# The first layer's output projection in rounded parts and remainders, over two passes of the token tiles

## The chip, the cores and the metric

The kernel runs on one core of a Trainium2 chip, in one launch. The metric is the device time of that launch in microseconds (us). PE is the TensorE matmul engine, DVE is VectorE, ACT is ScalarE, POOL is GpSimd, SP is SyncE, whose queue issues every DMA of this kernel.

## The reference

A two-layer encoder trunk over 1024 tokens of width 1024, float32:

```
hn = rms_norm(x, attn_norm)
q, k, v, gate = split(hn @ attn_w_in)           # 16 heads of 64, 4 key/value groups
o = windowed_gqa_sink(q, k, v, sink)            # |t - s| <= 128, ALiBi, a sink logit per head
x = x + (o * silu(gate)) @ attn_w_out           # the product that the change touches
hn = rms_norm(x, delta_norm)
x = x + deltanet_mixer(hn, ...)                 # bidirectional gated DeltaNet
out = rms_norm(x, final_norm)
```

## The kernel before

Everything is written for the five engines by hand, with semaphores between them. `layer0_order` writes one list of events, `AEV`, and each engine walks the list in this order and executes the events that are its own. The order of the list is therefore the order of work on every engine, and an engine that waits holds back all that stands behind it.

**Layer 0.** The 1024 tokens are 8 tiles of 128. Attention runs over steps B = 0 to 31, which are 4 head groups times 8 blocks of queries. In step B the PE makes the logits of block B (`log`, line 1691) and, for block B-1, the transposes of the probabilities (`tr`, line 1702) and the product with the values (`pv`, line 1717). The DVE masks (`mask`, line 1263), scales (`norm`, line 1282) and multiplies with the gate (`gate`, line 1291, which counts `o_done`); the ACT copies the transposes (`pTc`, line 1010) and takes the exponentials (`exp`, line 1001). Between these pieces `fill(n)` puts n items of a second stream, so that the PE has work while the chain of the attention goes through ACT and DVE. In the head groups 0 to 2 that stream is the input projection of the next group; it is computed in a split form: a float32 operand is rounded to float32r by the ACT (`rnd`, line 969), the remainder is computed by the POOL (`split`, line 884), and a product is three matmuls with float32r operands: part times part, part times remainder, remainder times part (line 1664).

**The output projection.** In steps 26 to 32 the stream is `op_items(t)`: for token tile t and each half hf of the output columns, 8 matmuls with plain float32 operands (line 1736) over j = 4 to 7, then 0 to 3, accumulate in bank 0 or 1. That is 128 products of 128x128 by 128x512. The DVE then adds the row of x (`add`, line 1300, `x1_half`). After each tile come the second layer's normalisation of the same tile: `sq` (sum of squares, ACT, line 953), `nrm` (mean on DVE line 1203, root on ACT line 956, reciprocal and scaling on DVE lines 1205 and 1206), `ntr` (two groups of four transposes on PE, line 1649), `nout` (times the norm weight, DVE, line 1217), `nhi` (rounding, ACT, line 962) and `nlo` (remainder, POOL, line 878, which counts `hn_done`). The buffer of `nout` has 4 halves in layer 0 and 3 in layer 1, so `nout` waits for an `nlo` that lies as many halves back.

**The handover.** At the end of the list `w1rnd` and `w1split` prepare the first two weight tiles of layer 1; `gl(0)` and later `gl(1)` (line 1628) compute the gate logits of the two token halves. The DVE takes up layer 1 when `hn_done` has reached 32, by a memset on line 1305 that releases the POOL's constants; a chain of small DVE operations and the memset of line 1339 stand between its two copies of gate logits (line 1320).

## Time and profile before

| what | value |
|---|---|
| median of 3 runs | 1349.49 us (1349.24 to 1351.25) |
| the profiled execution | 1347.07 us, its span 1345.3 us |
| granted TensorE clock, mean | 0.989 |
| PE busy | 1283.9 us, 95% of the span |
| DVE, ACT, POOL busy | 828.2 us, 686.7 us, 237.1 us |
| chain that ended last | PE 78%, DVE 10%, ACT 8% |
| line 1736, plain float32 matmuls | 256 records for 128 products, 119.0 us |

A row of the timeline has the start, the duration, the engine, the line and operation, what is written and read, and the number of instructions merged. Matmuls overlap in the pipeline, so the time that one costs is the distance between two starts, not the duration of a record. A plain float32 matmul leaves two records.

### The profile page before, as it was taken

To read this page: it belongs to the slowest core of one execution; us is meant where nothing else is said; L and a number is where in the kernel's file an instruction comes from. 1 tells how busy PE (TensorE), PEld (TensorE's weight loads), DVE (VectorE), ACT (ScalarE), POOL (GpSimd) and SP (SyncE) were. 2 spreads that over 40 slices of the span, in tenths; PEclk is the share of its full clock that TensorE was granted. 3 is DMA by queue.
4 is the path that set the end of the run, shared out by engine and by line. 5 is a ranking of instruction groups with operands and counts; after the bars stand their busy time and mean duration, and the time that the engine had idled before them with its cause. 6 is when DMAs were issued, how large, how long until landed. Compare 5 with 4: busy or idle time off the path is not lost.

```text
span 1345.3 us, 23303 instructions
## 1 busy us (share of the span) xinstructions
PE 1283.9 (95%) x8701; PEld 945.6 (70%) x8701; DVE 828.2 (62%) x2324; ACT 686.7 (51%) x1789; POOL 237.1 (18%) x164
## 2 busy tenths in 40 slices
PE   5999999999999999778999999999999999989997
PEld 4866766666644445667888888888888888865643
DVE  5334445444434533795897878979788796863343
ACT  6245465464544532525657476574855748553121
POOL 7220111020001113123203031040310403100000
PEclk9999999999999999888999999999999999999999
DMA  5110001011121111101002111111111101053111
GB/s 194 32 36 28 32 32 32 17 39 57 63 94 63 48 64 62 49 32 48 33 18 78 33 48 48 33 64 33 51 46 44 65 21 64 1 213 117 48 66 76
DMA packets 19408, 74.68 MB, mean 56 GB/s; under 512 B 3040, under 2 KB 3296, under 8 KB 17760
## 3 DMA queue, kind: packets, MB, share of 16 engines
q1 hardware_dynamic: 19296, 73.18, 15.6%
q8 instruction: 71, 1.16, 0.3%
q14 instruction: 41, 0.34, 0.1%
HBM read 61.04 MB, written 12.12 MB: 54 GB/s over the span
## 4 chain that ended last, share of the span: by engine, by line
PE 78%; DVE 10%; ACT 8%; issue 2%; DMA 2%; POOL 0%; SPq 0%; DVEq 0%; POOLq 0%
PE bank L1761 19%; PE bank L1664 17%; PE bank L1736 8%; PE bank L1801 4%; PE bank L1691 4%; PE bank L1776 3%; PE bank L1717 3%; DVE arena L1403 3%; PE bank L1702 3%; PE bank L1853 2%; PE bank L1860 2%; PE bank L1886 2%; PE bank L1834 2%; PE bank L1835 2%; PE bank L1846 2%
## 5 line engine op out<-in xcount | busy, mean ns | idle before, releaser
L1761 PE MATMUL bank<-hn_hi,w_hi 128*128 128x512 f32 x512 | 222.9, 435 | 0.5 <-ACT arena L1044 0.5
L1761 PE MATMUL bank<-hn_hi,w_lo 128*128 128x512 f32 x512 | 202.6, 396 | 0.0
L1761 PE MATMUL bank<-hn_lo,w_hi 128*128 128x512 f32 x512 | 201.8, 394 | 0.0
L1664 PE MATMUL bank<-hn_hi,w_hi 128*128 128x512 f32 x320 | 136.8, 428 | 0.5 <-ACT arena L981 0.2
L1664 PE MATMUL bank<-hn_hi,w_lo 128*128 128x512 f32 x320 | 125.9, 393 | 0.0
L1664 PE MATMUL bank<-hn_lo,w_hi 128*128 128x512 f32 x320 | 125.6, 392 | 0.0
L1736 PE MATMUL bank<-arena 128*128 128x512 f32 x256 | 119.0, 598 | 0.0
L919 POOL TENSOR_TENSOR w_lo<-arena,w_hi 128x1024 fp32r<-128x1024 f32 x24 | 59.8, 2490 | 302.1 <-ACT w_hi L1075 302.1
L1761 PEld LDWEIGHTS bank<-hn_hi,w_lo 128*128 128x128 f32 x512 | 97.1, 190 | 22.2
L1263 DVE CUSTOM_DVE_ANT_0 arena<-bank,arena 128x384 f32<-128x384 f32 (+1 forms) x128 | 70.1, 582 | 67.1 <-issue 66.7
L1761 PEld LDWEIGHTS bank<-hn_hi,w_hi 128*128 128x128 f32 x512 | 98.0, 191 | 16.4 <-ACT arena L1044 0.7
L1761 PEld LDWEIGHTS bank<-hn_lo,w_hi 128*128 128x128 f32 x512 | 98.1, 192 | 12.5
L1010 ACT ACTIVATE arena<-bank 128x512 f32<-128x512 f32 x88 | 52.2, 597 | 103.5 <-PE bank L1702 103.5
L1403 DVE SCALAR_TENSOR_TENSOR arena<-arena,cw 128x1024 f32<-128x1024 f32 x72 | 101.9, 1415 | 1.2
L884 POOL TENSOR_TENSOR w_lo<-arena,w_hi 128x1024 fp32r<-128x1024 f32 x20 | 48.0, 2402 | 266.5 <-ACT w_hi L969 266.5
L1664 PEld LDWEIGHTS bank<-hn_hi,w_hi 128*128 128x128 f32 x320 | 60.6, 189 | 32.1 <-issue 22.8
L1736 PEld LDWEIGHTS bank<-arena 128*128 128x128 f32 x256 | 44.9, 190 | 44.5 <-issue 42.3
L1001 ACT ACTIVATE arena<-arena 128x384 f32<-128x384 f32 (+1 forms) x128 | 73.6, 578 | 1.6 <-DVE arena L1272 1.4
L1061 ACT ACTIVATE arena<-bank,arena 128x128 f32<-128x128 f32 x112 | 41.5, 370 | 61.0 <-PE bank L1846 61.0
L878 POOL TENSOR_TENSOR hn_lo<-hn_half,hn_hi 128x512 fp32r<-128x512 f32 x32 | 43.7, 1383 | 157.2 <-ACT hn_hi L962 157.2
L1664 PEld LDWEIGHTS bank<-hn_hi,w_lo 128*128 128x128 f32 x320 | 60.3, 189 | 13.2
L1377 DVE SCALAR_TENSOR_TENSOR arena<-bank,arena 128x128 f32<-128x128 f32 x256 | 68.2, 343 | 2.0 <-ACT arena L1087 1.7
(236 smaller groups left out, 2567.4 us busy)
## 6 DMA issues: line engine op xcount, KB each, us to landing
arena<-in_w SPq DMA_DIRECT2D x52, 512.0 KB, 3.4
arena<-in_x SPq DMA_DIRECT2D x16, 512.0 KB, 4.7
arena<-gc_scratch SPq DMA_DIRECT2D x8, 1024.0 KB, 4.6
x_scratch<-arena SPq DMA_DIRECT2D x8, 512.0 KB, 2.6
arena<-x_scratch SPq DMA_DIRECT2D x8, 512.0 KB, 3.7
out<-arena SPq DMA_DIRECT2D x8, 512.0 KB, 2.6
oT_scratch<-arena SPq DMA_DIRECT2D x7, 512.0 KB, 4.9
arena<-oT_scratch SPq DMA_DIRECT2D x7, 512.0 KB, 7.4
```

The source lines that it names most:

```text
L884: gp.tensor_tensor(w0_lo[:, tile % 2], ring0[:, tile % 2], w0_hi[:, tile % 2].bitcast(F32), ALU.subtract).then_inc(w0_split, 1)
L919: gp.tensor_tensor(w_lo[:, t % 2], ring1[:, t % 2], w_hi[:, t % 2].bitcast(F32), ALU.subtract).then_inc(w_split, 1)
L1001: sc.activation(pr[:, sl, 0:w], pr[:, sl, 0:w], ACT.Exp, bias=small0[:, HPG + hd:HPG + hd + 1], accum_out=small0[:, 3 * HPG + hd:3 * HPG + ...
L1010: sc.activation(pT[:, i], pT_bank(TR[B, i])[:], ACT.Copy).then_inc(pT_done, 1)
L1263: ve.tensor_tensor_reduce(out=pr[:, sl, 0:w], in0=s_bank(hd)[:, 0:w], in1=bias[:, hd, off:off + w], scale=1.0, scalar=small0[:, 7 * HPG + ...
L1377: ins = ve.scalar_tensor_tensor(wq[:, d, c, part], bank_of[:, cc * P:(cc + 1) * P], head_tab2[:, h % 2, 7, u:u + 1], ET[:, d, c], ALU.mult ...
L1403: link(ve.scalar_tensor_tensor(dst, src, tap, dst, ALU.mult, ALU.add))
L1664: ins = te.matmul(bank[r % 2][:], wp[:, tile % 2, k], hp[:, k, hf * HALF:(hf + 1) * HALF], start=(k == 0 and m == 0), stop=(k == KT - 1 an ...
L1691: te.matmul(s_bank(hd)[:, 0:P * len(kt)], qT[rows, g % 2, pair, n * P:(n + 1) * P], kz[g % 2][rows, kt[0] * P:(kt[-1] + 1) * P], start=Tru ...
L1736: ins = te.matmul(b[:], oT[:, j, t * P:(t + 1) * P], wout[:, j, hf * HALF:(hf + 1) * HALF], start=(j == 4), stop=(j == 3))
L1761: ins = te.matmul(b[:], wp[:, t % 2, k], hp[:, k, hf * HALF:(hf + 1) * HALF], start=(k == 0 and m == 0), stop=(k == KT - 1 and m == 2))
L1801: ins = te.matmul(fin_bank(w)[:], oT_e[:, j, t * P:(t + 1) * P], wout_e[:, j, hf * HALF:(hf + 1) * HALF], start=(j == first), stop=(j == K ...
```

## The change

The output projection takes the split form. The weights `wout0` are rounded by the ACT (`wornd`) and their remainders computed by the POOL (`wosplit`), 8 rows j of 128x1024; the gated attention output is rounded and split tile by tile (`ornd`, `osplit`), 16 pieces of 128x512. Each of the 128 products becomes three matmuls with float32r operands.

The projection is made in two passes. The first takes j = 0 to 3, which need the head groups 0 and 1 only, for the tiles 3, 4, 5, 6, 7, 0, 1, 2; the second takes j = 4 to 7 for the tiles 0 to 7. Each pass adds into the row of x, so there are 32 adds instead of 16, and five tiles travel to `x1_d` and back between the passes. `sq` and `nrm` become two events. The transposes of tile t-2, not t-1, stand within tile t, and three of the last four halves come after `gl(0)`. `nout` writes into the place of `hn_lo` and no longer waits for an `nlo`.

Cut to its core:

```diff
-            def op_items(t):
-                orders = [(hf, j) for hf in range(2) for j in (4, 5, 6, 7, 0, 1, 2, 3)]
...
+            def op_items(part, t):
+                items = [[("op", part, t, hf, j)] for hf in range(2) for j in range(4 * part, 4 * part + 4)]
+                for hf in range(2):
+                    items[4 * hf + 3].append(("add", part, t, hf))
+                if part == 0:
+                    after = OP_SEQ.index((0, t)) + 2
+                    if after < NT:
+                        items[0] += [("ornd", after), ("osplit", after)]
+                else:
+                    items[-1].append(("sq", 1, t))
+                    if t >= 2:
+                        items[1] += turned_half(t - 2, 0)
+                        items[3] += turned_half(t - 2, 1)
+                    if t >= 1:
+                        items[4].append(("nrm", 1, t - 1))
                 return items
+            def turned_half(t, hf):
+                return [(what, 1, t, hf) for what in ("ntr", "nout", "nhi", "nlo")]
+            def late_op(t):
+                split = [("ornd", NT + t), ("osplit", NT + t)]
+                if stream:
+                    stream[max(0, len(stream) - 8)] += split
+                else:
+                    put(*split)
+                stream.extend(op_items(1, t))
...
-                if 2 <= B - (A_GROUPS - 1) * NT < NT + 1:
-                    stream += op_items(B - (A_GROUPS - 1) * NT - 2)
+                late = B - (A_GROUPS - 1) * NT
+                if late == 1:
+                    put(*[(what, i) for i in range(2) for what in ("ornd", "osplit")])
+                if late == 2:
+                    for part, t in OP_SEQ[:NT]:
+                        stream.extend(op_items(part, t))
+                if 2 <= late < NT + 1:
+                    late_op(late - 2)
...
                     put(("exp", B))
+                    if late in (1, 3, 4):
+                        for j in {1: (0, 1), 3: (4, 5), 4: (6, 7)}[late]:
+                            put(("wornd", j), ("wosplit", j))
...
                     put(("norm", B))
+                if late == 1:
+                    for j in (2, 3):
+                        put(("wornd", j), ("wosplit", j))
...
+            put(*turned_half(NT - 2, 0))
             put(("gl", 0), ("nrm", 1, NT - 1))
...
+            put(*turned_half(NT - 2, 1), *turned_half(NT - 1, 0), *turned_half(NT - 1, 1))
...
+        OP_SEQ = [(0, t) for t in (3, 4, 5, 6, 7, 0, 1, 2)] + [(1, t) for t in range(NT)]
...
+            sp.wait_ge(acc_full, acc_rank(A_GROUPS - 1, W0_TILES - 1, 0) + 1)
+            for i in range(2):
+                sp.dma_start(hn_f[:, 4 * i:4 * i + 4, 0:HALF],
+                             wout0[:, 2 * i:2 * i + 2].rearrange("p j (f n) -> p (j f) n", f=2)).then_inc(ld_wout[i], 16)
...
-                    if u == 0 and j in (0, 4, 6):
-                        pe.wait_ge(ld_wout[{4: 0, 6: 1, 0: 2}[j]], 16)
-                    if j == 6:
-                        pe.wait_ge(o_done, (A_GROUPS - 1) * NT + t + 1)
-                    ins = te.matmul(b[:], oT[:, j, t * P:(t + 1) * P], wout[:, j, hf * HALF:(hf + 1) * HALF],
-                                    start=(j == 4), stop=(j == 3))
+                        if hf == 0:
+                            pe.wait_ge(oT_split, i + 1)
+                    if hf == 0 and i in (0, NT):
+                        pe.wait_ge(w0_split, A_GROUPS * W0_TILES + j + 1)
...
+                    for m, (op, wp) in enumerate(((o_hi, w_rows_hi), (o_lo, w_rows_hi), (o_hi, w_rows_lo))):
+                        ins = te.matmul(bank[u % 2][:], op, wp, start=(j == 4 * part and m == 0), stop=(j == 4 * part + 3 and m == 2))
```

**Place 1, the first products of step 26, on the PE.** Before, a product is one row and the first one waits for the load of the weights (`ld_wout0_0`):

```order
L1691 MATMUL bank<-arena 128x384 [waits s_masked] x2
L1736 MATMUL bank<-arena 128x512 [waits ld_wout0_0,acc_free0]
L1736 MATMUL bank<-arena 128x512
L1702 MATMUL bank<-ident,arena 128x128 [waits p_norm,pT_done]
L1702 MATMUL bank<-ident,arena 128x128 [waits p_norm] x3
L1736 MATMUL bank<-arena 128x512 [waits o_done,ld_wout0_1]
```

In the changed kernel a product is three rows (line 1842), `hn_hi` and `hn_lo` name the places that now hold the rounded weights and their remainders for j = 0 to 3:

```order
L1793 MATMUL bank<-arena 128x384 [waits s_masked] x2
L1842 MATMUL bank<-hn_hi,oT_hi 128x512 [waits w0_split,oT_split,acc_free0]
L1842 MATMUL bank<-hn_hi,oT_lo_58 128x512
L1842 MATMUL bank<-hn_lo,oT_hi 128x512
L1842 MATMUL bank<-hn_hi,oT_hi 128x512 [waits w0_split]
L1842 MATMUL bank<-hn_hi,oT_lo_58 128x512
L1842 MATMUL bank<-hn_lo,oT_hi 128x512
L1804 MATMUL bank<-ident,arena 128x128 [waits p_norm,pT_done]
```

Each of the first four products now waits for one more step of `w0_split`, which the POOL counts when a remainder is done.

**Place 2, step 25, on the ACT and the POOL.** Before, the exponentials of step 25 are followed by a copy out of the last projection tile:

```order
L1001 ACT_TABLE_LOAD
L1001 ACTIVATE arena<-arena 128x384 [waits negm_done]
L1001 ACTIVATE arena<-arena 128x384 x3
L1003 ACTIVATE arena<-arena 128x4
L985 ACTIVATE arena<-bank 128x512 [waits o_done,acc_full]
```

Now the four roundings of the weights j = 0 to 3 stand between them:

```order
L1105 ACT_TABLE_LOAD
L1105 ACTIVATE arena<-arena 128x384 [waits negm_done]
L1105 ACTIVATE arena<-arena 128x384 x3
L1107 ACTIVATE arena<-arena 128x4
L1058 ACTIVATE hn_hi<-hn_plain 128x2x512 [waits ld_wout0_0] x2
L1058 ACTIVATE hn_hi<-hn_plain 128x2x512 [waits ld_wout0_1] x2
L1089 ACTIVATE arena<-bank 128x512 [waits o_done,acc_full]
```

and on the POOL, where nothing stood between the last weight tile of layer 0 (line 884 before, 956 now) and the first remainder of layer 1, there is now this, of which the second row are the remainders that the PE waits for:

```order
L956 TENSOR_TENSOR w_lo<-arena,w_hi 128x1024 [waits w0_rounded] x18
L969 TENSOR_TENSOR oT_lo_58<-oT_plain_56,oT_hi 128x4x128 [waits oT_rounded] x2
L962 TENSOR_TENSOR hn_lo<-hn_plain,hn_hi 128x2x512 [waits w0_rounded] x4
L969 TENSOR_TENSOR oT_lo_58<-oT_plain_56,oT_hi 128x4x128 [waits oT_rounded] x3
L962 TENSOR_TENSOR wout_late_lo<-wout_late,w_hi 128x1024 [waits w0_rounded] x2
```

**Place 3, step 31, on the ACT of the changed kernel.** This is what stands between the squares of tile 2 (line 1038) and those of tile 3, with the last exponentials (line 1105) and the root of tile 2 (line 1045):

```order
L1038 ACTIVATE arena,stat<-arena 128x1024 [waits xT_done,x1_half]
L1105 ACT_TABLE_LOAD
L1105 ACTIVATE arena<-arena 128x256 [waits negm_done]
L1105 ACTIVATE arena<-arena 128x256 x3
L1107 ACTIVATE arena<-arena 128x4
L1066 ACTIVATE oT_hi<-oT_plain_57 128x512 [waits op_full,o_done]
L1051 ACTIVATE hn_hi<-hn_plain 128x4x128 [waits half_done] x2
L1045 ACT_TABLE_LOAD
L1045 ACTIVATE stat<-stat 128x1 [waits ms_done]
L1038 ACTIVATE arena,stat<-arena 128x1024 [waits xT_done,x1_half]
```

The normalisation of two tiles falls into one step here, where before it was one tile per step.

## Rows read from the trace of the kernel before

**Rows 1.** Windows view, steps 26 to 32: length, busy us of each engine, clock, DMA.
```profile
372.00:517.00 145.00, 145.00 (x517) 69.07 (x513) 58.38 (x171) 63.15 (x125) 23.21 (x16) 1.00 0.18 66
```
**Rows 2.** Timeline, PE: the longest run of plain products and what follows it.
```profile
499.24 11.32 PE L1736 MATMUL bank<-arena 128*128 128x512 f32 x26
510.40 0.60 PE L1649 MATMUL bank<-ident,arena 128*128 128x128 f32 x4
```
**Rows 3.** Timeline, PE: first and last of 18 float32r matmuls in a row.
```profile
336.49 0.39 PE L1664 MATMUL bank<-hn_hi,w_hi 128*128 128x512 f32 x1
...
340.35 0.39 PE L1664 MATMUL bank<-hn_hi,w_lo 128*128 128x512 f32 x1
```
**Rows 4.** Timeline, PE: the start of step 26, transposes included.
```profile
372.30 1.98 PE L1736 MATMUL bank<-arena 128*128 128x512 f32 x4
374.12 0.60 PE L1702 MATMUL bank<-ident,arena 128*128 128x128 f32 x4
```
**Rows 5.** Timeline: ACT's last exponential of step 25, a rounding, and POOL's remainders.
```profile
369.69 0.19 ACT L1003 ACTIVATE arena<-arena 128x4 f32<-128x4 f32 x1
...
337.87 1.05 ACT L969 ACTIVATE w_hi<-arena 128x1024 fp32r<-128x1024 f32 x1
...
339.00 2.39 POOL L884 TENSOR_TENSOR w_lo<-arena,w_hi 128x1024 fp32r<-128x1024 f32 x1 [18.16 <-ACT w_hi L969]
...
506.20 4.66 POOL L889 TENSOR_TENSOR w_lo<-arena,w_hi 128x1024 fp32r<-128x1024 f32 x2 [4.06 <-ACT w_hi L1014]
```
**Rows 6.** Groups by line, ACT then DVE: busy us, mean ns, idle us before.
```profile
L962 ACT ACTIVATE hn_hi<-hn_half 128x512 fp32r<-128x512 f32 x16 | 10.1, 632 | 41.2 <-DVE hn_half L1217 41.2
L953 ACT ACTIVATE arena<-arena 128x1024 f32<-128x1024 f32 x8 | 8.5, 1058 | 24.6 <-DVE arena L1300 24.6
L956 ACT ACT_TABLE_LOAD x6 | 7.7, 1283 | 0.1
L1001 ACT ACTIVATE arena<-arena 128x256 f32<-128x256 f32 x8 | 4.0, 498 | 0.0
...
L1300 DVE TENSOR_TENSOR arena<-bank,arena 128x512 f32<-128x512 f32 x16 | 11.1, 692 | 51.1 <-PE bank L1736 51.1
L1217 DVE TENSOR_TENSOR hn_half<-bank,g 128x512 f32<-128x512 f32 x15 | 10.3, 688 | 13.9 <-PE bank L1649 13.9
L1206 DVE TENSOR_SCALAR arena<-arena,stat 128x1024 f32<-128x1024 f32 x8 | 6.0, 754 | 0.3
```
**Rows 7.** Timeline: DVE's scaling of probabilities without and with POOL at work.
```profile
370.32 1.41 DVE L1282 TENSOR_SCALAR arena<-arena 128x384 f32<-128x384 f32 x4
...
462.33 2.43 DVE L1282 TENSOR_SCALAR arena<-arena 128x384 f32<-128x384 f32 x4
...
462.76 1.46 POOL L878 TENSOR_TENSOR hn_lo<-hn_half,hn_hi 128x512 fp32r<-128x512 f32 x1 [14.63 <-ACT hn_hi L962]
```
**Rows 8.** Chain of waits, its piece behind the last product, then timeline up to layer 1.
```profile
517.45 5.56 PE bank L1628 x24
...
522.85 1.04 PE L1649 MATMUL bank<-ident,arena 128*128 128x128 f32 x8
...
524.92 2.55 POOL L878 TENSOR_TENSOR hn_lo<-hn_half,hn_hi 128x512 fp32r<-128x512 f32 x2 [8.17 <-ACT hn_hi L962]
...
535.15 0.62 DVE L1320 COPY arena<-bank 32x512 f32<-32x512 f32 x1
```
**Rows 9.** Windows view, two stretches of layer 1, then timeline, PE, after a gap.
```profile
588.00:592.00 4.00, 1.65 (x43) 1.65 (x45) 3.89 (x12) 0.00 (x0) 0.00 (x0) 0.90 0.00 0
592.00:596.00 4.00, 3.54 (x32) 2.71 (x30) 3.89 (x5) 0.00 (x0) 0.00 (x0) 0.68 0.00 0
...
556.95 0.63 PE L1761 MATMUL bank<-hn_hi,w_lo 128*128 128x512 f32 x1
557.38 0.63 PE L1761 MATMUL bank<-hn_hi,w_hi 128*128 128x512 f32 x1
```
**Rows 10.** DMA issues: loads of the output weights, KB each, median us to landing.
```profile
arena<-in_wout SPq DMA_DIRECT2D x3, 1024.0 KB, 4.9
```

161 lines of the change are left out of this document (102 added, 59 removed).

## The prediction, made before the changed kernel ran

> **What bounds the kernel now.** I read the windows view first, over the stretch in which the output projection runs. The PE is busy for all of its 145 us at the full clock, while DVE, ACT and POOL have 58, 63 and 23 us of work [rows 1]. The stage is bound by the PE: a shorter product shortens it directly, until another engine is late. So I read next what one product costs in either form, and then where the new work of ACT and POOL stands ahead of a PE instruction.
>
> **The products.** The longest run of plain ones is 26 records, 13 products, and the next instruction starts 11.16 us later, so one costs 0.858 us [rows 2]. The 18 float32r matmuls start over 3.86 us, 17 distances of 0.227 us, so three cost 0.681 us [rows 3]. These have the operand shapes of the new ones (a 128x128 stationary operand, 128x512 moving, a new stationary operand each time). The saving is 128 x (0.858 - 0.681) = **-22.6 us**. Four transposes among plain products put the PE back by 0.43 us, and the patterns of steps before 26 give nearly the same among float32r ones; I take no difference. Bounds: nothing saved if the new form does not run as in [rows 3]; -22.6 us if all new work is hidden.
>
> **The first four products of step 26.** Each needs its own weight remainder. ACT ends the exponentials of step 25 at 369.9, and only then rounds: 1.05 us for one, about 1.0 us for each further; the POOL starts 0.1 us behind a rounding and takes 2.4 us for one, 4.66 us for two in a row [rows 5]. So the POOL starts at 371.0 and has the four remainders at 373.4, 375.8, 378.1 and 380.4. The two pieces of attention output ahead of it (1.3 us each, as the remainders of [rows 8]) are rounded when step 25 begins, some 8 us earlier, and are no hindrance. The weights are no hindrance either: their load takes 4.9 us a MB [rows 10] and is now issued when the last projection of the first token half is done, before step 24, so 2 MB have some 17 us. The PE wants the first product at 372.3 [rows 4] and, with a set of transposes between, the fourth at 372.3 + 3 x 0.68 + 0.43 + 0.2 = 375.0. It gets the fourth at 380.45. **+5.5 us**, and since the PE has no slack anywhere in this stage, nothing gives it back. Behind the waiting product stand the transposes of step 25's probabilities and all of step 26; they are late by the same and nothing else in the stage was waiting for more. Bounds: 4.5 us if the exponentials end a little earlier against the PE, 7 us if POOL is slowed by the DVE. The other four weight rows are rounded in steps 27 and 28 and wanted in step 30, two steps of about 16 us later: nothing.
>
> **The steady part of the stage.** POOL gets 8 remainders of 2.4 us and 16 of 1.3 us, 39 us on top of 23 us; ACT 8 x 1.0 + 16 x 0.63 = 18 us on top of 63; DVE 16 x 0.69 = 11 us on top of 58 [rows 1, 5, 6]. In a stage of about 130 us each is still far from full, and in steps 26 to 30 I find each release ahead of the PE by some microseconds: a bank is wanted again 2.7 us after it was filled, an add takes 0.69 us, and the one add that stands behind `norm` has a further run of logits and four products before it is missed.
>
> In step 31 it is tight. I count from the PE's last product of tile 2 in the second pass. Add 0.7, squares 1.25, table load 1.28, four exponentials of 0.5 and the small one 0.2: the ACT is done at 5.4. The DVE then scales (four times about 0.29, 1.15 us), adds (0.69) and turns out the second half of tile 1 (0.69): 8.0. ACT rounds it (0.63), loads the table for the root (1.28), takes the root (0.2): 10.1; the DVE's reciprocal and the scaling of 0.75 us end at 11.1. The PE meanwhile has `pv` (1.45), tile 3's eight products (5.45), two groups of transposes (0.87) and two products (1.4): at 9.3 it wants tile 2, scaled. It waits 1.8 us, and 2.8 us if a POOL remainder lies under the scaling of the probabilities, for then four of these took 2.43 us and not 1.41 [rows 6, 7]. The `pv` of the last block waits some 0.3 us for its copy. **+2.5 us**, between 0 (if this chain is covered) and 5 (if it repeats at the neighbouring tiles). Before, no such wait shows [rows 1].
>
> The row above is the place for a rule of the Trainium skill, "GPSIMD Engine Reference", section Specifications: POOL shares its SBUF interfaces with VectorE and contends with DVE instructions in a two-port mode or with two SBUF inputs. The trace agrees, 2.43 against 1.41 us [rows 7]. It speaks against this change, which more than doubles POOL's work in the stage; by it alone, each of six scalings would lose 1 us, which reaches the PE only in step 31.
>
> **The handover to layer 1.** The last product ended at 517.45; gate logits took 5.56 us, the transposes followed, and the last two POOL remainders ended at 527.47, 10.0 us behind the last product. From there the path is the DVE: its constants, a memset, its second copy at 535.15, 7.7 us later [rows 8]. Now tile 6's first half is turned ahead of the gate logits (0.43, and a wait of 0.2 for its scaling) and three halves come behind them. From the last product: 6.25 to the end of the gate logits, transposes 0.45, `nout` 0.69, rounding 0.63, then three remainders in a row, 3 x 1.27: 11.9. That is 1.9 us later; but two groups of transposes, 0.87 us, have left the stream ahead of the last product. **+1.1 us**, between 0.3 and 2. The PE's own side (a stall of 0.7 us between the turned halves) ends just ahead of that chain, and the first weight tiles of layer 1, whose load is now issued 11 us and not 27 us ahead of the end, still land before they are rounded.
>
> **At nothing.** `nout` no longer waits for `nlo`: in both layers what it waited for was the PE's transposes (13.9 us in [rows 6], nothing for POOL), so nothing is gained. The extra DMA traffic of the five tiles has several tiles of time; the load of tile t+3 follows the scaling of tile t and is wanted 13 us behind it, for two transfers of 3 to 5 us. Layer 0's start keeps its order.
>
> **Sum.** -22.6 + 5.5 + 2.5 + 1.1 = -13.5 us, against the profiled execution's 1347.07 us: 1333.6 us. That execution was 2.4 us under the median; against the median the forecast is 1349.49 - 13.5 = **1336 us**.
>
> **The rivals.**
> *The starved stretch is covered (chance 0.16).* If the weights were ready, or the waits fell into slack that I don't see, only the handover is left: -22.6 + 1.1 to 2 = about -21, 1328 us. Against it: the PE has no idle time in that stage, and ACT cannot round before its exponentials.
> *The clock falls in it (0.14).* For about 9 us the PE would work some 0.7 us in every 2.35. In layer 1 a stretch with 1.65 and 3.54 us of small matmuls in 4 us had a granted clock of 0.90 and then 0.68, towards 1.2 GHz, and float32r matmuls at that level start 0.43 us apart, not 0.227 [rows 9]. Five microseconds of it cost 2.5 us, and with the waits of step 31 doubled the sum is -8: 1341 us, up to 1345. Against it: what runs there are 128x512 matmuls, with the full clock before them, and the stretch is short. The Trainium skill, "TensorE: Matmul & The Clock Gate", Part 1, has the slow clock as the default that activity lifts, which by this trace [rows 9] is what a thin stretch risks.
> *The adds become the bound (slower, 0.07).* There are 32 adds, and each bank is wanted again after four products. In every step one add stands behind `norm`, which waits for the exponentials. It has about 3.5 us of cover. If each of the 32 were late by more than 13.5 / 32 = 0.42 us, the gain is gone; if every one waited for a scaling of 2.43 us of which half is covered, 32 x 1.2 = 38 us would make it 1374 us, and one in two 1355 us. Against it: DVE waited 51.1 us for the PE ahead of its 16 adds [rows 6], 3 us each.
> *The new form costs as much as the plain one (0.05).* The change then only adds its waits: 1349.5 + 9 = 1358 us. Against it: [rows 3] is the same form.
>
> **How the numbers follow.** Likeliest (0.53): 1336 us, from 1331 to 1341, its terms at their bounds. The remaining 0.05 is a gain eaten down to nothing by several waits of step 31's kind. From 1328 to 1344 lie the likeliest case, most of the covered one and the clock's. This kernel's measurement tells about 0.2%, 2.7 us, from no change. Faster: 0.53 + 0.16 + 0.14, rounded to 0.84; same 0.06; slower 0.10.
>
> **What would show it.** Right: 384 matmuls of the projection, 0.227 us apart; four waits of the PE for POOL at the start of step 26, 5.5 us together, and the POOL's four remainders in one block; one wait of about 2 us of tile 2's transposes for the DVE scaling in step 31; the last `nlo` about 12 us behind the last product. Wrong: idle PE time ahead of products with the DVE add as releaser, more than one starved place, or a granted clock under 1 between 370 and 390 us.

## The result and the profile after

| | us |
|---|---|
| before, median of 9 runs | 1350.18 (1349.07 to 1352.00) |
| changed, median of 9 runs | 1343.81 (1342.54 to 1348.23) |
| ratio | 0.9956, 95% interval 0.9945 to 0.9966 |
| forecast | 1336, range 1328 to 1344 |

The change gains 6.4 us by the medians; the forecast was 13.5. The sign was right and the time lies in the range, but more than half of the expected gain is missing. The profiled execution of the changed kernel took 1348.23 us, the longest of its nine, and that of before 1347.07 us, 3.1 us under its median. The two executions are therefore compared by stages, where both have the same work.

The page of the changed kernel, its busy times by engine; they answer to the table of the section on time and profile:

```profile
PE 1273.6 (95%) x8829; PEld 975.2 (72%) x8829; DVE 854.4 (63%) x2340; ACT 692.0 (51%) x1806; POOL 277.5 (21%) x188
```

The PE has 10 us less to do, the POOL 40 us more. The logits of each step (line 1691 before, 1793 now) make good milestones, as they stand at the same place of the list in both kernels. The logits of a step come in two halves, the second at the step's start and the first in the middle of the step before, with some eight products between two milestones. The timeline of the PE before, with the second half of step 26 and the first halves of steps 27 and 28:

```profile
371.45 0.92 PE L1691 MATMUL bank<-arena 64*128 64x384 f32 x4
380.68 0.92 PE L1691 MATMUL bank<-arena 64*128 64x384 f32 x4
...
399.26 0.92 PE L1691 MATMUL bank<-arena 64*128 64x384 f32 x4
```

The same of the changed kernel, with the PE's waits and the POOL's remainders between the first two milestones (operands that share a buffer bear the name of `hn_hi` or `hn_lo` in this view; they are the weight parts here):

```profile
371.76 0.92 PE L1793 MATMUL bank<-arena 64*128 64x384 f32 x4
371.22 9.60 POOL L962 TENSOR_TENSOR hn_lo<-hn_plain,hn_hi 128x1024 fp32r<-128x1024 f32 x4 [5.11 <-ACT hn_hi L1058]
373.76 0.47 PE L1842 MATMUL bank<-hn_hi,oT_hi 128*128 128x512 f32 x1 [1.08 <-POOL hn_lo L962]
376.11 0.50 PE L1842 MATMUL bank<-hn_hi,oT_hi 128*128 128x512 f32 x1 [1.42 <-POOL hn_lo L962]
378.55 0.80 PE L1842 MATMUL bank<-hn_hi,oT_hi 128*128 128x512 f32 x1 [0.52 <-POOL hn_lo L962]
380.87 0.79 PE L1842 MATMUL bank<-hn_hi,oT_hi 128*128 128x512 f32 x1 [0.68 <-POOL hn_lo L962]
...
384.02 0.63 PE L1842 MATMUL bank<-hn_lo,oT_hi 128*128 128x512 f32 x1
384.44 0.63 PE L1842 MATMUL bank<-hn_hi,oT_hi 128*128 128x512 f32 x1
...
388.29 0.92 PE L1793 MATMUL bank<-arena 64*128 64x384 f32 x4
396.36 0.92 PE L1793 MATMUL bank<-arena 64*128 64x384 f32 x4
399.83 0.40 PE L1842 MATMUL bank<-hn_hi,oT_hi 128*128 128x512 f32 x1
404.29 0.92 PE L1793 MATMUL bank<-arena 64*128 64x384 f32 x4
412.36 0.92 PE L1793 MATMUL bank<-arena 64*128 64x384 f32 x4
```

Three things are to be read there. From 396.36 to 412.36 is an undisturbed step, 16.00 us; before, the same took 18.58 (380.68 to 399.26). So 16 products save 2.58 us, 0.161 us each, 20.6 us for the 128.

In an undisturbed half the fourth product starts 3.47 us behind the logits (396.36 to 399.83), in step 26 9.11 us behind them: it is **5.64 us** late. The POOL's four remainders form one block from 371.22 to 380.82, and the product starts 0.05 us behind it.

From the fourth product to the next logits it takes 4.46 us in the undisturbed half and 7.42 in step 26: **2.96 us** more, with no wait in them. The matmuls start 0.42 us apart (384.02, 384.44) and not 0.23. The windows view (columns as in [rows 1]) shows what goes with it, the granted clock, and shows it a second time in step 31:

```profile
371.00:391.00 20.00, 16.31 (x62) 10.46 (x61) 10.46 (x21) 9.34 (x19) 10.84 (x5) 0.74 0.06 24
391.00:405.00 14.00, 14.00 (x68) 10.26 (x66) 5.87 (x19) 5.58 (x9) 2.59 (x2) 1.00 0.36 118
...
480.00:490.00 10.00, 6.98 (x31) 5.70 (x32) 5.17 (x11) 5.18 (x9) 3.78 (x3) 0.83 0.36 107
```

Before, both stretches had a granted clock of 1.00, as the whole stage in [rows 1]. There are also waits that the forecast did not have, of the product for the add, at the starts of steps 28 and 29. The timeline of the changed kernel, DVE and POOL ahead of them, is to be set against [rows 7]:

```profile
407.95 5.68 DVE L1383 TENSOR_SCALAR arena<-arena 128x384 f32<-128x384 f32 x4
408.54 4.88 POOL L962 TENSOR_TENSOR wout_late_lo<-wout_late,w_hi 128x1024 fp32r<-128x1024 f32 x2 [10.00 <-ACT w_hi L1058]
413.55 1.28 DVE L1402 TENSOR_TENSOR arena<-bank,arena 128x512 f32<-128x512 f32 x2
414.28 0.50 PE L1842 MATMUL bank<-hn_hi,oT_hi 128*128 128x512 f32 x1 [1.01 <-DVE arena L1402]
...
424.18 4.88 POOL L962 TENSOR_TENSOR wout_late_lo<-wout_late,w_lo 128x1024 fp32r<-128x1024 f32 x2 [8.16 <-ACT w_lo L1058]
424.51 6.44 DVE L1383 TENSOR_SCALAR arena<-arena 128x384 f32<-128x384 f32 x4
429.02 1.39 POOL L969 TENSOR_TENSOR oT_lo<-oT_plain,oT_hi 128x512 fp32r<-128x512 f32 x1
...
431.60 0.50 PE L1842 MATMUL bank<-hn_hi,oT_hi 128*128 128x512 f32 x1 [1.25 <-DVE arena L1402]
```

Four scalings of the probabilities (line 1282 before, 1383 now) take 5.68 and 6.44 us, against 1.41 undisturbed. The add stands behind them on the DVE, and the PE behind the add. (The scalings of step 25 took 5.63 us beside the block of four remainders; there the PE was waiting for these remainders in any case.) The two steps take 17.08 and 17.32 us instead of 16.00, 2.4 us together. A closer look at the first of these fours, by line and in two short windows (count, then shortest, median and longest in ns, first and last start):

```profile
L1383 DVE TENSOR_SCALAR arena<-arena x2: 414/418/423, 408.0 to 408.3; 128x384 f32<-128x384 f32 x2
...
L1383 DVE TENSOR_SCALAR arena<-arena x2: 2528/2545/2562, 408.6 to 411.1; 128x384 f32<-128x384 f32 x2
```

The first two start before the POOL and take 0.41 us. The other two take 2.53 and 2.56 us, each as long as one of the POOL's remainders (2.44 us each by the row of the pair above). The loss follows the length of the POOL instruction, as if a scaling were held until that instruction is over and not merely slowed. The experiments below bear this out with other numbers of neighbours.

Step 31, DVE, ACT and PE of the changed kernel:

```profile
471.98 1.06 ACT L1038 ACTIVATE arena<-arena 128x1024 f32<-128x1024 f32 x1 [1.53 <-DVE arena L1402]
...
477.06 3.20 DVE L1383 TENSOR_SCALAR arena<-arena 128x256 f32<-128x256 f32 x4
...
480.18 0.68 DVE L1402 TENSOR_TENSOR arena<-bank,arena 128x512 f32<-128x512 f32 x1
480.91 0.50 PE L1842 MATMUL bank<-w_hi,oT_hi 128*128 128x512 f32 x1 [1.60 <-DVE arena L1402]
...
482.14 1.28 ACT L1045 ACT_TABLE_LOAD   x1
...
484.68 0.66 PE L1751 MATMUL bank<-ident,arena 128*128 128x128 f32 x4 [2.11 <-DVE arena L1310]
```

The forecast chain is there (square sum, exponentials, scalings, table load for the root, scaled tile, transposes), but it stops the PE twice: 1.60 us at the add and 2.11 us at the scaled tile, **3.7 us**. A wait of 0.32 us ahead of the gate logits belongs to the handover, where the forecast had it.

The table sums the stage, from the second half's logits of step 26 to the first transposes of layer 1 (line 1916 now). "Again" is a second profiled execution of each kernel; those of the experiments follow below.

| stretch | before | before again | changed | changed again |
|---|---|---|---|---|
| logits 26, second half, to logits 27, first | 9.23 | 9.23 | 16.53 | 15.10 |
| to logits 31, second half | 86.99 | 86.99 | 74.26 | 74.27 |
| to gate logits | 49.22 | 49.22 | 51.23 | 49.61 |
| to first transposes of layer 1 | 18.93 | 18.92 | 20.12 | 20.10 |
| sum | 164.37 | 164.36 | 162.14 | 159.08 |
| from there to the end of the span | 809.5 | 811.6 | 812.6 | 812.7 |

### The profile page after: what moved, and what is told of

Same layout as the page of the kernel before. It is cut to its first block, busy times and chain, and to the rows that moved or that the text cites. A ratio compares the mean times of both kernels' runs of the same rounds, so it can differ in the third digit from the quotient of the medians.

```text
span 1346.5 us, 23647 instructions
## 1 busy us (share of the span) xinstructions
PE 1273.6 (95%) x8829; PEld 975.2 (72%) x8829; DVE 854.4 (63%) x2340; ACT 692.0 (51%) x1806; POOL 277.5 (21%) x188
## 3 DMA queue, kind: packets, MB, share of 16 engines
q8 instruction: 72, 1.18, 0.4%
## 4 chain that ended last, share of the span: by engine, by line
PE 74%; DVE 11%; ACT 9%; issue 3%; DMA 1%; POOL 1%; SPq 0%; DVEq 0%; ACTq 0%; POOLq 0%
PE bank L1866 19%; PE bank L1766 17%; PE bank L1842 5%; PE bank L1906 4%; PE bank L1881 4%; PE bank L1793 3%; PE bank L1804 3%; PE bank L1819 3%; DVE arena L1505 3%; PE bank L1958 2%; PE bank L1965 2%; PE bank L1991 2%; PE bank L1940 2%; PE bank L1939 2%; PE bank L1951 2%
## 5 line engine op out<-in xcount | busy, mean ns | idle before, releaser
L1866 PEld LDWEIGHTS bank<-hn_lo,w_hi 128*128 128x128 f32 x512 | 98.1, 192 | 12.2
L1766 PEld LDWEIGHTS bank<-hn_lo,w_hi 128*128 128x128 f32 x320 | 60.9, 190 | 8.3
L1881 PE MATMUL bank<-arena 128*128 128x512 f32 x120 | 59.6, 625 | 6.0 <-DMA arena<-oT_scratch 3.4
L1383 DVE TENSOR_SCALAR arena<-arena 128x384 f32<-128x384 f32 (+1 forms) x128 | 60.4, 535 | 1.1
```

Of the source, the lines that this page charges most:

```text
L1383: ve.tensor_scalar(pr[:, sl, 0:w], pr[:, sl, 0:w], small0[:, 5 * HPG + hd:5 * HPG + hd + 1], None, ALU.mult).then_inc(p_norm, 1)
L1766: ins = te.matmul(bank[r % 2][:], wp[:, tile % 2, k], hp[:, k, hf * HALF:(hf + 1) * HALF], start=(k == 0 and m == 0), stop=(k == KT - 1 an ...
L1866: ins = te.matmul(b[:], wp[:, t % 2, k], hp[:, k, hf * HALF:(hf + 1) * HALF], start=(k == 0 and m == 0), stop=(k == KT - 1 and m == 2))
L1881: ins = te.matmul(bank[u % 2][:], oT_e[:, j, t * P:(t + 1) * P], wout_e[:, j, hf * HALF:(hf + 1) * HALF], start=(j == 0), stop=(j == FIN_H ...
```

## The experiments

Each kernel ran with runs of the kernel before on the same chip, so the ratios can be compared. One percent is 13.5 us. "Stage" is the sum row of the table above, in the profiled execution.

| kernel | median us | ratio, interval | stage us |
|---|---|---|---|
| changed, again | 1344.41 | 0.9958 (0.9944 to 0.9973) | 159.08 |
| weights 0 to 3 early | 1340.39 | 0.9918 (0.9905 to 0.9931) | 155.32 |
| weights 4 to 7 behind the scaling in the list | 1346.77 | 0.9963 (0.9949 to 0.9976) | 162.43 |
| root ahead of the exponentials | 1343.02 | 0.9936 (0.9924 to 0.9948) | 157.31 |
| one plain matmul per product | 1358.02 | 1.0053 (1.0041 to 1.0065) | 173.85 |
| weights 4 to 7 at the starts of steps 27, 28 | 1344.63 | 0.9962 (0.9947 to 0.9978) | 158.94 |
| square sum behind the exponentials | 1343.21 | 0.9952 (0.9935 to 0.9969) | 159.08 |
| first combination | 1338.46 | 0.9914 (0.9897 to 0.9932) | 151.96 |
| weights 4 to 7 all at the start of step 27 | 1340.67 | 0.9923 (0.9905 to 0.9940) | 155.30 |
| second combination | 1335.68 | 0.9892 (0.9873 to 0.9912) | 151.50 |
| second combination, normalisation earlier | 1333.97 | 0.9869 (0.9848 to 0.9889) | 148.89 |
| before, again (one run) | 1348.46 | none | 164.36 |

### The weights' remainders early

```diff
-                    if late in (1, 3, 4):
-                        for j in {1: (0, 1), 3: (4, 5), 4: (6, 7)}[late]:
+                    if late in (3, 4):
+                        for j in {3: (4, 5), 4: (6, 7)}[late]:
...
-                if late == 1:
-                    for j in (2, 3):
+                if late == 0:
+                    for j in range(4):
```

> The changed kernel with the four weight rows j = 0 to 3 rounded and split in step 24, behind the scaling of the probabilities, and not in step 25. Theory A (the four waits of the PE and a fall of TensorE's clock behind them): in the profile of the changed kernel the fourth product starts 5.5 us late and the matmuls behind it start 0.43 us apart, not 0.23, until 387, some 3.3 us more. Both go: 8 to 9 us faster than the changed kernel, 1335 to 1336 us, the granted clock between 372 and 390 us is 1.00. Rival B (the clock would have fallen anyway, or falls elsewhere instead): only the 5.5 us of waits go, 1338 us. Rival C (the POOL work now lies under the DVE's scaling of step 25 and the wait only moves): under 3 us.

Measured: 0.9918, 5.1 us better than the changed kernel by the ratios, less than the 8 to 9 us expected. The four waits for the POOL are gone, the first stretch takes 9.75 us (372.99 to 382.74) instead of 16.53, and the clock does not fall in it. The windows view:

```profile
371.00:391.00 20.00, 18.68 (x92) 12.98 (x92) 11.45 (x31) 9.88 (x25) 7.10 (x5) 1.00 0.16 53
```

Of the 1.82 us that are left over 7.93, 1.01 is a wait of the transposes for a scaling: the four scalings of step 25 took 4.21 us here, beside three remainders of the attention output that now run under them. So a part of the wait moved, as the third theory had it. The late remainders of the weights were what starved the PE, and the slow clock went with them. The expected 8 to 9 us had counted the full 3 us of slow clock, which the repeated runs below show in some executions only.

### One plain matmul instead of three

```diff
-                    for m, (op, wp) in enumerate(((o_hi, w_rows_hi), (o_lo, w_rows_hi), (o_hi, w_rows_lo))):
-                        ins = te.matmul(bank[u % 2][:], op, wp, start=(j == 4 * part and m == 0), stop=(j == 4 * part + 3 and m == 2))
+                    ins = te.matmul(bank[u % 2][:], o_hi.bitcast(F32), w_rows_hi.bitcast(F32), start=(j == 4 * part), stop=(j == 4 * part + 3))
```

> The changed kernel in its new order, with all roundings and remainders computed, but each of the 128 products is one plain float32 matmul of the rounded parts; the products with the remainders are left out. Theory A (the form of the product is worth 128 x (0.858 - 0.697) = 20.6 us, the new order costs the rest): about 15 to 20 us slower than the changed kernel, since longer products cover some of its waits, so 8 to 14 us slower than the kernel before. Rival B (the new form saves little, the order costs little): within 5 us of both.

Measured: 1.0053. The form of the product is worth 13 us against the changed kernel (0.9956), with the order and the other engines' work unchanged; this kernel leaves out the products with the remainders. That is less than 20.6, and less than the 15 to 20 expected, since the plain form covers some of the waits: none at the starts of steps 28 and 29, although the scalings take just as long there. The PE's waits at the start of step 26 and the window around them:

```profile
376.20 1.12 PE L1841 MATMUL bank<-hn_hi,oT_hi 128*128 128x512 f32 x2 [1.24 <-POOL hn_lo L962]
...
408.22 5.60 DVE L1383 TENSOR_SCALAR arena<-arena 128x384 f32<-128x384 f32 x4
```

```profile
371.00:391.00 20.00, 15.63 (x59) 7.01 (x58) 12.32 (x27) 11.21 (x21) 11.05 (x6) 1.00 0.09 30
```

The same four waits (1.09, 1.24, 0.86, 1.18 us) stand there with the clock at 1.00. Between two waits the PE works longer on a plain product. That fits the theory that a thin stretch costs the clock, but it is one execution, and its PE is busy for 15.63 us of the window, within the 15.09 to 16.82 of the kernels whose clock fell.

### The root ahead of the exponentials

```diff
-                    if t >= 1:
+                    if t >= 1 and t != 3:
                         items[4].append(("nrm", 1, t - 1))
+                    if t == 2:
+                        items[-1].append(("nrm", 1, 2))
```

> The changed kernel with the root of tile 2 of layer 1 taken straight behind its squares, ahead of the last exponentials, so that no table load for a root stands behind them. Theory A (the wait in step 31 is the chain exponentials, scaling, add, rounding, table load, root, scaling of the row): the PE's wait of 2.1 us for the scaled row of tile 2 goes, and with it the clock's fall behind it, 2 to 4 us faster than the changed kernel. The wait of 1.6 us for the add at 479 us stays, or grows by the 0.7 us by which the exponentials start later. Rival B (the add is what counts, and the rest follows from it): under 1 us.

Measured: 0.9936. The wait of 2.11 us for the scaled tile is gone, the wait for the add has grown from 1.60 to 2.02 us, and the stretch from the logits of step 31 to the gate logits takes 49.25 us instead of 51.23. So the wait of 2.11 us was the table load and root behind the round of the tile before. The fall of the clock in step 31, which was expected to go with it, stayed: 0.88 between 470 and 480. This kernel does not touch step 26, and yet its first stretch took 13.67 us and not 16.53: the fall of the clock there differs from execution to execution.

### Three places for the weights 4 to 7

The first try only wrote them behind the scaling in the list:

```diff
-                    if late in (1, 3, 4):
-                        for j in {1: (0, 1), 3: (4, 5), 4: (6, 7)}[late]:
+                    if late == 1:
+                        for j in (0, 1):
...
                     put(("norm", B))
+                if late in (3, 4):
+                    for j in {3: (4, 5), 4: (6, 7)}[late]:
+                        put(("wornd", j), ("wosplit", j))
```

> The changed kernel with the weight rows j = 4 to 7 rounded and split behind the scaling of steps 27 and 28, and not ahead of it. Theory A (POOL's two remainders in a row hold the DVE's four scalings up, which took 5.7 and 6.4 us and not 1.4, so the add behind them is late and the PE idles 1.0 and 1.3 us): scalings back at about 1.4 us, no PE wait for the add at the start of steps 28 and 29, 2.3 us faster than the changed kernel. Rival B (the DVE is merely slow there because of the DMA traffic or the bank): scalings stay long, no change. Rival C: the remainders now lie under something else on the DVE of the next step and the gain is under 1 us.

Measured: 0.9963, no difference. The scaling is an instruction of the DVE, so a rounding that stands behind it in the list does not wait for it on the ACT. What moved is the order on the ACT and the POOL: in step 27 the remainder of the attention output now runs ahead of the two of the weights (POOL, 1.42 us from 406.87, then 4.93 us from 408.24), and all three lie under the scalings (6.68 us from 406.71). The second four took 5.42 us, and the PE waited 2.02 and 1.05 us for the adds. The edit did not take the remainders out from under the scalings, so it decides nothing between the theories, but it shows the scalings growing with the number of POOL instructions beside them.

The second try, on the changed kernel:

```diff
                     put(("log", B, 1), ("mask", B, 1), ("neg", B))
+                    if late in (3, 4):
+                        for j in {3: (4, 5), 4: (6, 7)}[late]:
+                            put(("wornd", j), ("wosplit", j))
```

> Rounding and remainder of the weight tiles 4 and 5 stand at the start of step 27, and of 6 and 7 at the start of step 28, right behind the mask, ahead of the turns of the probabilities, instead of behind the exponentials. Theory, that two remainders in a row on GpSimd hold up the four scalings on VectorE and that the add and the product behind them come late: the four scalings of steps 27 and 28 take 1.4 to 2.4 us together instead of 5.7 and 6.4, the waits of 1.0 and 1.25 us for the adds at the starts of steps 28 and 29 go, and the kernel is 2 to 2.4 us faster than the changed kernel of the same chip, ratio to the kernel before 0.994. Rival, that the scalings are slow through something else of the steps (the wider window of keys, the transposes' evictions): scalings of 5 us and more stay, nothing gained. Second rival, that the remainders now hold up the mask or the copies of the turns at the step's start, and the loss only moves: scalings short, but the turns wait and the steps stay at 17 us.

Measured: 0.9962, nothing gained instead of 2 to 2.4 us, but one of the two collisions is gone. The ACT runs ahead of the PE, and what stands at its start of step 28 runs under the scalings of step 27. The timeline of this kernel, DVE, POOL and PE (lines have moved by three):

```profile
404.70 6.69 DVE L1386 TENSOR_SCALAR arena<-arena 128x384 f32<-128x384 f32 x4
404.85 1.42 POOL L972 TENSOR_TENSOR oT_lo<-oT_plain,oT_hi 128x512 fp32r<-128x512 f32 x1 [7.82 <-ACT oT_hi L1069]
406.24 4.93 POOL L965 TENSOR_TENSOR wout_late_lo<-wout_late,w_lo 128x1024 fp32r<-128x1024 f32 x2
...
412.05 0.50 PE L1845 MATMUL bank<-hn_hi,oT_hi 128*128 128x512 f32 x1 [2.01 <-DVE arena L1405]
```

Three POOL instructions in a row are 6.32 us to 411.17, and the four scalings end at 411.39, just behind them. The step behind has no collision and takes 16.00 us. The first half of step 28 here has a lower clock again (0.91 between 405 and 425), the third place where that shows, and again beside a wait of the PE.

The third try puts all four where the POOL has time:

```diff
                     put(("log", B, 1), ("mask", B, 1), ("neg", B))
+                    if late == 3:
+                        for j in range(4, 8):
+                            put(("wornd", j), ("wosplit", j))
```

> The changed kernel with the weight tiles 4 to 7 all rounded and split at the start of step 27, behind the mask and ahead of the turns. In the last run but two the tiles 6 and 7, put at the start of step 28, still ran under the scalings of step 27 (GpSimd 406.24 to 411.17, VectorE's four scalings 404.70 to 411.39), since ScalarE runs half a step ahead of TensorE; the tiles 4 and 5 at the start of step 27 ran from 391.05 to 395.78 and met no scaling, and the step behind the other one took 16.00 us. Here GpSimd should be busy with the four from about 391 to 401, and the scalings of step 27 start at 404.7. Theory (scalings held by remainders, add late): scalings of steps 27 and 28 take 1.4 to 2.4 us, no wait for an add at the starts of steps 28 and 29, both steps 16.0 us, 2.2 to 2.4 us off the stage against the changed kernel. Rival (slow through something else): scalings of 5 us and more stay in at least one of them. Second rival: the other instructions of VectorE under the remainders (mask, evictions) become late and a wait shows in step 27.

Measured: 0.9923. The timeline of this kernel, POOL and DVE:

```profile
391.47 4.75 POOL L965 TENSOR_TENSOR wout_late_lo<-wout_late,w_hi 128x1024 fp32r<-128x1024 f32 x2
396.15 4.78 POOL L965 TENSOR_TENSOR wout_late_lo<-wout_late,w_lo 128x1024 fp32r<-128x1024 f32 x2
...
405.12 2.44 DVE L1386 TENSOR_SCALAR arena<-arena 128x384 f32<-128x384 f32 x4
...
421.42 1.41 DVE L1386 TENSOR_SCALAR arena<-arena 128x384 f32<-128x384 f32 x4
```

The scalings are back at 2.44 us (with one remainder of 1.41 us beside them, as in [rows 7]) and 1.41 us. No wait for an add is left in steps 27 to 30, and both steps take 16.0 us; the second stretch of the table takes 71.90 us instead of 74.26. This theory is shown: the POOL holds the scalings, the scalings the add, the add the PE. The first stretch was 13.66 us here, so the rest of the stage's gain is a clock that fell less.

### The square sum behind the exponentials

```diff
+                    if t == 3:
+                        items[0].insert(0, ("sq", 1, 2))
+                    if t != 2:
                         items[-1].append(("sq", 1, t))
```

> In step 31 the square sum of token tile 2 stands on ScalarE behind the exponentials of that step instead of ahead of them; nothing else is moved. In the changed kernel ScalarE waits 1.53 us there for the add of that tile, squares 1.25 us, and only then comes to the table load and the exponentials, so the scalings on VectorE end at 480.2 and the add behind them holds the product up by 1.60 us. Theory, that the exponentials late by the square sum are what makes the add late: the scalings start some 2.5 us earlier, the wait of 1.60 us for the add goes, and the wait of 2.11 us for the normalised tile stays or grows by up to 1 us, as the square sum is later: 0.6 to 1.6 us faster than the changed kernel. Rival, that the add is late through the scalings' own length under GpSimd's remainder (3.20 us for four): the wait stays above 1 us and the time does not move.

Measured: 0.9952 against 0.9958 for the changed kernel beside it, no difference that the times can tell. The trace can. PE of this kernel in step 31:

```profile
479.34 0.50 PE L1845 MATMUL bank<-w_hi,oT_hi 128*128 128x512 f32 x1 [0.18 <-DVE arena L1405]
...
483.10 0.66 PE L1754 MATMUL bank<-ident,arena 128*128 128x128 f32 x4 [2.11 <-DVE arena L1313]
```

The wait for the add fell from 1.60 to 0.18 us and the other stayed. The stretch takes 48.19 us against 49.61 in the changed kernel's second execution, both at the full clock: 1.4 us, as expected.

### The changed kernel again, and the one before again

> The changed kernel itself once more, on the chip of the three kernels that follow, so that they can be set against it there. Expected: a ratio to the kernel before of 0.9956 within its interval of 0.9945 to 0.9966. My account of it in one profiled execution: products 0.161 us shorter each (24 matmuls of 0.232 us), 20.6 us in all, less 8.6 us in the first half of step 26 (waits 5.5, slower clock 3.1), 2.4 us at the starts of steps 28 and 29, 5.6 us in step 31 and 1.2 us at the handover. If the fall of the granted clock differs between executions, the window 371 to 391 reads anything between 0.74 and 1.00 here with the same waits in it, and the stage from the logits of step 26 to the first transposes behind the layer is up to 3 us shorter.

> The kernel before once more, for a second profiled execution. Its first one took 1347.07 us, 3.1 us under the median of all its runs, and from the first transposes behind layer 0 to the end it needed 809.5 us, while the twelve other profiled executions of this study (the changed kernel, and kernels that differ only ahead of that point) needed 811.3 to 813.2, all with a lower granted clock between 1200 and 1240 us. Theory, that the fall of the clock in layer 1 comes and goes with the execution and the first profile was a favourable one: 811 to 813 us behind the transposes here, a time near 1350, and the same 164.4 us for the stage of the change. Rival, that the changed kernel itself slows layer 1 by 2 to 3 us: 809.5 us again.

The changed kernel gave 0.9958, the same as at first. Its first stretch had the same waits and a clock of 0.91 instead of 0.74, and took 15.10 us, and step 31 had the full clock. Over the seven profiled executions with the four waits and float32r products that stretch took 13.66, 13.67, 13.68, 15.10, 16.05, 16.50 and 16.53 us, against 7.93 undisturbed and 13.6 with the 5.64 us of waiting alone. The granted clock was under 1 in all seven (371 to 391 us: 0.74 in the three longest, 0.91 in the other four), and the fall costs between 0.1 and 3.0 us there; what lies under the waits costs nothing.

The kernel before, once more, needed 811.6 us behind the stage and not 809.5. The windows view over the place, first execution and second:

```profile
1200.00:1240.00 40.00, 36.57 (x190) 20.16 (x191) 15.02 (x43) 14.44 (x46) 0.00 (x0) 1.00 0.58 213
```

```profile
1200.00:1240.00 40.00, 36.46 (x186) 20.24 (x187) 14.99 (x43) 14.41 (x46) 0.00 (x0) 0.96 0.56 211
```

The changed kernel has 0.92 and 0.95 there. So 2.1 of the 3 us that it seems to lose in layer 1 come and go in the kernel before too, most of them (1.5 us) between 1165 and 1209 us. That takes away the ground for the rival, that the change slows layer 1 by 2 to 3 us; with two executions of the kernel before, a difference of 1 us is not excluded.

### The combinations

The first combination: weights 0 to 3 early, 4 to 7 as in the second try, the square sum behind the exponentials, and the last lines of the list as here:

```diff
-            put(*turned_half(NT - 2, 0))
+            put(*turned_half(NT - 2, 0), *turned_half(NT - 2, 1))
             put(("gl", 0), ("nrm", 1, NT - 1))
-            put(*turned_half(NT - 2, 1), *turned_half(NT - 1, 0), *turned_half(NT - 1, 1))
+            put(*turned_half(NT - 1, 0), *turned_half(NT - 1, 1))
```

> All the moves together: the weight tiles 0 to 3 rounded and split in step 24 (as in the first run of this study), tiles 4 to 7 at the starts of steps 27 and 28, the square sum of tile 2 behind the exponentials of step 31, and both transposed halves of tile 6 ahead of the gate logits. If the causes named are separate and add up: the changed kernel less 5 (early weights), 2.3 (starts of steps 28 and 29), 1 (step 31) and 0 to 1 (handover), that is 8 to 9 us under it and a ratio to the kernel before of 0.989 to 0.990. Rival, that some of the moved waits only come back in the next step or that the clock falls somewhere else: no better than the first run's 0.9918.

The second combination takes the third try for the weights 4 to 7:

> Weight tiles 0 to 3 rounded and split in step 24, tiles 4 to 7 at the start of step 27, the square sum of tile 2 behind the exponentials of step 31, both halves of tile 6 turned ahead of the gate logits. It differs from the combination run before by tiles 6 and 7 alone, whose collision with the scalings of step 27 still cost a wait of 2.02 us there (ratio 0.9914). Theory: that wait goes and nothing takes its place, ratio 0.990, 1336.5 us where the other gave 1338.5. Rival: four remainders in a row on GpSimd make the remainder of the attention output late in step 27 or 28, no gain.

And with the normalisation of tile 2 earlier:

```diff
-                        items[4].append(("nrm", 1, t - 1))
+                        items[2 if t == 3 else 4].append(("nrm", 1, t - 1))
```

> As the kernel before it in this call, with the normalisation of token tile 2 (mean square, root, scaling of the tile) two items earlier in step 31, right behind the scaling of the probabilities. In the changed kernel TensorE waits 2.11 us in that step for the normalised tile to turn. Theory: the root's table load (1.28 us on ScalarE) then lies under the scalings of the probabilities instead of behind the round of the tile before, the wait of 2.11 us falls to about 0.5, but the add of tile 3 now stands behind the scaled tile (0.75 us and more) on VectorE and its wait grows from 0.2 to about 1: 0.5 to 1 us faster than without. Rival: the wait for the add takes back all of it, no difference.

Measured: 0.9914, 0.9892 and 0.9869. The first fell short of its 0.989 to 0.990; a collision was left, with a wait of 2.02 us. Without it the second reached 0.9892 (0.990 expected), with steps 27 to 30 at 16.0 us each. The handover from the gate logits to the first transposes takes 18.6 us in all three instead of 20.1, but nothing is won by it: the group of transposes that now stands ahead of the gate logits waits 0.87 us there, and the last two stretches of the table take 68.28 us in the first combination and 68.31 in the kernel that moved the square sum alone. In the third the wait of 2.1 us for the scaled tile is gone and the one for the add is 1.47 us, here on the PE:

```profile
469.75 1.14 DVE L1386 TENSOR_SCALAR arena<-arena 128x256 f32<-128x256 f32 x4
...
471.55 0.51 PE L1845 MATMUL bank<-w_hi,oT_hi 128*128 128x512 f32 x1 [1.47 <-DVE arena L1405]
```

With the wait of 0.18 us for that add in the second combination, that is 0.8 us of waiting less, as expected. The rest of the 2.6 us by which its stage is shorter is the clock, which was 0.83 between 470 and 480 in the second combination and 1.00 here. The third one is faster than both kernels of this study, 17.7 us (1.31%) under the one before and about 12 under the changed one.

## Why the prediction was wrong

- **The products** (-22.6 us): right in kind, a little large. The distance in the projection's own matmuls is 0.232 us, not the 0.227 of [rows 3], so a product costs 0.697 us and the 128 save 20.6 us. The term was mis-sized by 2.0.
- **The first four products of step 26** (+5.5): right. The POOL's block was forecast for 371.0 to 380.4 and stood at 371.22 to 380.82, the fourth product came at 380.87 (forecast 380.45), and it is 5.64 us late.
- **The clock in that stretch** (a rival with a chance of 0.14): this happened, in all seven profiled executions with these waits, at 0.1 to 3.0 us where the rival said 2.5. I had argued that 128x512 matmuls with the full clock before them would keep it. The runs show that they do not.
- **The steady part** (nothing): this step failed. The weights j = 4 to 7 stood at nothing because their remainders are wanted two steps later; what these hold up while they are computed was not looked at. (The POOL's added work is 40 us by the forecast's own terms, not 39; measured are 277.5 against 237.1.) I priced the POOL's hold on the scalings at 1.0 us from [rows 7], where a single POOL instruction of 1.46 us stands beside them, and used it for the weight remainders, which are 2.4 us long and come in pairs. The four scalings lost 4.3 and 5.0 us, more than the 3.5 us of cover that I had named for the add: +2.4 us in steps 28 and 29. The mechanism of the rival "the adds become the bound" was at work in two steps of six, and an add was late in step 31 as well. The kernel with these remainders moved away has the two steps at 16.0 us and no such wait. I cited the sentence of the Trainium skill that POOL shares its interfaces with VectorE, and took the size from one row. The Trainium skill, "SBUF — State Buffer", section "SBUF: two separate sides", states that the shared pair of ports is locked for a whole instruction and the loser fully blocks. The trace agrees, with scalings of 2.53 and 2.56 us beside remainders of 2.44.
- **Step 31** (+2.5): the chain was right and the size too small. The transposes waited 2.11 us (forecast 1.8 to 2.8), but I had the add of the same chain arrive in time, and it cost 1.60 us more. That makes 3.7, and up to 1.6 more where the clock falls.
- **The handover** (+1.1): right, 1.2 us. From the end of the last product to the first transposes of layer 1 it takes 21.0 us instead of 18.9, the wait of 0.32 us included, and two groups of transposes (0.87 us) have left the stream ahead of it.

With the clock of the changed kernel's second execution the terms are -20.6 + 5.6 + 1.5 + 2.4 + 3.7 + 1.2 = -6.2 us; its stage against that of before gives -5.3, and the medians of the nine runs -6.4. The terms thus close to within 0.9 us. About half of that is the way of counting: the three waits ahead of the gate logits are 4.0 us of idle time, but the starts beside them are 2.00, 2.51 and 0.72 us apart instead of 0.23, which is 4.5 us. Against the forecast, 2.4 us of the missing 7 are the collisions, 2.0 the product, 1.2 step 31 and some 1.5 the clock.

What stays open is what decides in a given execution whether the clock falls, and why the projection's matmuls are 0.232 us apart and those of the input projection 0.227. Part of the fall was not separated from the waits by an experiment of its own.

## What to carry to other kernels

Price a contention by the lengths and the number of instructions that will stand beside each other, not by the difference seen at another pair: if a row shows that an instruction is longer by most of the length of its neighbour, it may be held by it, and a longer neighbour then holds it longer. When a new operation is moved "ahead" in a list that several engines walk, look up where its own engine is at that point, as that engine may run half a step before the others. And where an engine that bounds the stage is made to wait in short pieces, add the clock to the price of the wait and take several executions, since one profile may show it or not.

## What the runs showed of the hardware

- A float32 scaling from SBUF to SBUF on the DVE loses about the length of the POOL instructions beside it: four took 1.41 us alone, 2.43 beside one of 1.46 us, 5.42 to 5.68 beside two of 2.4 us, and 6.44 to 6.69 beside these two and one of 1.4 us. The add of the same engine, which reads one operand from PSUM, took 0.68 to 0.69 us under POOL work as without. The Trainium skill, "SBUF — State Buffer", section "Who interferes with whom", states that a DVE instruction with at most one SBUF input and outside the two-port modes does not contend; the trace agrees.
- In and behind a stretch of the PE with four waits of 0.5 to 1.4 us each between 128x512 matmuls, these start 0.42 us apart instead of 0.23, and the granted clock of 20 us is 0.74. That is the lower level, 1.2 GHz, for a part of the window. With the same waits two other executions had 0.74 and four 0.91. The clock had been 1.00 before.
- The same kernel's layer 1 had a granted clock of 1.00 or 0.96 between 1200 and 1240 us, in two executions whose stages of the change agree to 0.01 us. What follows the stage took 809.5 us in one and 811.6 in the other, so a single profile can be off by 2 us outside the place of a change.
